# Operands of the causal mask product in mixer F: bf16 tiles in place of f32 tiles

### Which function is being tuned?

```python
def forgetting_attention(q, k, v, log_f):
    """Causal FoX attention. q,k,v: (B,H,S,hd); log_f: (B,H,S) float32 log forget gates."""
    B, H, S, hd = q.shape
    scale = hd ** -0.5
    c = jnp.cumsum(log_f, axis=-1)
    kpos = jnp.arange(S)

    def block(i):
        t0 = i * Q_BLOCK
        t = t0 + jnp.arange(Q_BLOCK)
        qb = lax.dynamic_slice_in_dim(q, t0, Q_BLOCK, axis=2)
        c_q = lax.dynamic_slice_in_dim(c, t0, Q_BLOCK, axis=2)
        s = (jnp.einsum('bhqd,bhkd->bhqk', qb, k).astype(jnp.float32) * scale
             + c_q[..., None] - c[:, :, None, :])
        s = jnp.where(kpos[None, :] <= t[:, None], s, NEG_INF)
        p = jax.nn.softmax(s, axis=-1).astype(v.dtype)
        return jnp.einsum('bhqk,bhkd->bhqd', p, v)
```

### What was edited?

The mask tile `future` is declared in bf16, and a second bf16 tile `unit` is filled with an identity by GpSimd at the start, after the other constants. The 16 mask products take `unit` and `future`; the accumulation into the f32 PSUM bank is as before. TensorE waits once, at the first unit of mixer F, until the eleventh constant is written.

```diff
-        future = sb("future", [P, P])
+
+        future = sb("future", [P, P], BF16)
+        unit = sb("unit", [P, P], BF16)
...
-        blank = ((ident, 0.0), (upto, 1.0), (before, 1.0), (future, 0.0), (power, -0.5))
+        blank = ((ident, 0.0), (upto, 1.0), (before, 1.0), (future, 0.0), (power, -0.5), (unit, 0.0))
...
-                    (future, ALU.is_ge, NEG, P - 1, -1, -1)):
+                    (future, ALU.is_ge, NEG, P - 1, -1, -1), (unit, ALU.not_equal, 1.0, 0, -1, 1)):
...
                     if m == F:
+                        if n == 16 * F:
+                            pe.wait_ge(s_const, 11)
                         for z in range(2):
-                            pe.matmul(sbank[(t + z) % 2][:, i * P:nk], ident[:], future[:], start=False,
+                            pe.matmul(sbank[(t + z) % 2][:, i * P:nk], unit[:], future[:], start=False,
                                       stop=True).then_inc(s_score, 1)
```

### Where does the old version spend its time?

How to read it: one execution, slowest core, us unless ns; L and a number is a source line. 1 busy time by engine, 2 the same in 40 slices (tenths; PEclk the granted TensorE clock), 3 DMA queues, 4 the chain that set the end, 5 groups by cost and what they waited for, 6 DMA issues and landing times.

```text
span 637.3 us, 7226 instructions
## 1 busy us (share of the span) xinstructions
PE 554.6 (87%) x2600; PEld 284.8 (45%) x2600; DVE 202.2 (32%) x640; ACT 143.5 (23%) x358; POOL 54.9 (9%) x84
## 2 busy tenths in 40 slices
PE   3999999999998999898999459998787888689774
PEld 1844447654675654444455325442222223235341
DVE  2212234245555541433658802130000000001146
ACT  3200132223332551323311212121100111111202
POOL 3100000000000000000000121211111111110103
PEclk9999999999999999999999679998888889799988
DMA  9999280200016001701100967999999999999983
GB/s 306 335 303 313 101 316 1 66 1 1 1 51 279 2 1 66 296 4 65 67 0 34 358 238 312 418 419 416 419 416 417 417 415 414 418 410 384 410 320 136
DMA packets 48610, 148.91 MB, mean 234 GB/s; under 512 B 9166, under 2 KB 21470, under 8 KB 40260
## 3 DMA queue, kind: packets, MB, share of 16 engines
q1 hardware_dynamic: 39756, 140.05, 56.6%
q0 software_dynamic: 4464, 8.10, 3.4%
q10 hardware_dynamic: 4360, 0.36, 0.6%
HBM read 140.36 MB, written 16.29 MB: 246 GB/s over the span
## 4 chain that ended last, share of the span: by engine, by line
PE 63%; DMA 24%; DVE 5%; issue 2%; ACT 2%; POOL 1%; SPq 1%; ACTq 0%; POOLq 0%; DVEq 0%
DMA ring<-in_w_up_dram 18%; PE bank_P L885 17%; PE bank_S L1064 10%; PE bank_P L982 8%; PE bank_P L896 6%; PE bank_S L924 4%; PE bank_T L939 3%; PE bank_O L959 2%; PE bank_P L889 2%; DMA h_scratch<-hrow 2%; PE bank_P L1116 2%; DMA ring<-y_scratch 1%; DMA y_scratch<-hrow,dest 1%; PE bank_O L1116 1%; PE bank_S L1061 1%
## 5 line engine op out<-in xcount | busy, mean ns | idle before, releaser
L1064 PE MATMUL bank_S<-ring,gb 128*64 128x512 f32 x416 | 105.2, 664 | 29.6 <-DMA ring<-in_w_up_dram 15.4
L885 PE MATMUL bank_P<-hT,ring 128*128 128x512 f32 x256 | 119.7, 601 | 0.0
L1064 PEld LDWEIGHTS bank_S<-ring,gb 128*64 128x64 f32 x416 | 33.1, 152 | 100.2 <-issue 100.2
L714 ACT ACTIVATE sc<-sc,negmax 128x128 f32<-128x128 f32 (+3 forms) x80 | 44.3, 554 | 102.7 <-DVE negmax L1386 102.6
L885 PEld LDWEIGHTS bank_P<-hT,ring 128*128 128x128 f32 x256 | 44.9, 190 | 46.0 <-issue 44.4
L1386 DVE CUSTOM_DVE_ANT_0 sc<-bank_S,gb 128x128 f32<-128x128 f32 (+3 forms) x80 | 36.3, 489 | 78.6 <-PE bank_S L924 37.7
L982 PE MATMUL bank_P<-ring,xo 128*128 128x512 f32 x128 | 59.2, 597 | 0.0
L1541 DVE COPY sc<-bank_S 128x256 f32<-128x256 f32 x16 | 6.8, 424 | 131.6 <-PE bank_S L1072 131.6
L896 PE MATMUL bank_P<-ring,hT 128*128 128x256 f32 x192 | 47.5, 392 | 0.7 <-ACT hT L663 0.7
L663 ACT ACTIVATE pt<-bank_T 128x128 f32<-128x128 f32 (+3 forms) x64 | 27.3, 429 | 64.6 <-PE bank_T L939 64.3
L896 PEld LDWEIGHTS bank_P<-ring,hT 128*128 128x128 f32 x192 | 35.7, 195 | 10.3 <-issue 5.1
(11 more groups left out here) (201 smaller groups left out, 547.3 us busy)
## 6 DMA issues: line engine op xcount, KB each, us to landing
ring<-in_w_gate_dram SPq DMA_DIRECT2D x30, 1024.0 KB, 14.8
ring<-in_w_up_dram SPq DMA_DIRECT2D x30, 1024.0 KB, 19.1
ring<-in_w_down_dram SPq DMA_DIRECT2D x30, 1024.0 KB, 22.2
ring<-in_w_in_dram SPq DMA_DIRECT2D x11, 1024.0 KB, 14.1
ring<-in_w_out_dram SPq DMA_DIRECT2D x4, 1024.0 KB, 6.8
y_scratch<-junk SPq DMA_DIRECT2D x1, 4096.0 KB, 16.7
ring<-y_scratch SPq DMA_DIRECT2D x8, 512.0 KB, 9.5
gb<-table_scratch SPq DMA_DIRECT2D x3, 1024.0 KB, 6.1
```

The lines of the kernel that those rows point to most:

```text
L714: act.activation(e, e, ACT.Exp, bias=negmax[:, t:t + 1], scale=-1.0, accum_out=lsum[:, t:t + 1]).then_inc(s_exp, 1)
L885: last = pe.matmul(o[:], w[:, step, (g % 2) * P:(g % 2 + 1) * P], hT[:, step, :], start=(step == 0), stop=(step == KC - 1))
L1064: last = pe.matmul(half_of(sbank[j], z), x_of(c), gate_up(b)[:, c, :, :], start=(c == 0), stop=(c == KC - 1))
```

### How long did it take before?

| what | value |
|---|---|
| median of 3 runs | 642.6 us |
| the profiled execution's own time | 639.0 us |
| its span | 637.3 us |
| TensorE busy, matmul / weight load | 554.6 us / 284.8 us |
| VectorE, ScalarE, GpSimd busy | 202.2, 143.5, 54.9 us |
| HBM traffic | 246 GB/s over the span |

### Did it help?

About level: a run takes 0.27% less time than it did.

The changed kernel takes 640.75 us (median of 14 runs, 637.21 to 643.27), the kernel before 642.68 us in the runs beside it (14 runs, 641.38 to 644.31). The ratio is 0.9973 with a 95% interval of 0.996 to 0.9986; taken of 642.68 us that is 0.9 to 2.6 us faster, most likely near 2 us.

The account below looks back on a forecast made before the run. The prediction took TensorE to bound mixer F (236 to 300 us). Savings of 4 x 0.44 + 3 x 0.3 = 2.7 us, and a few tenths from the second bank, led to 639.5 us, range 638.0 to 641.4 us.

Parts of the forecast that it names:

- mixer F is bound by TensorE: In mixer F, 236 to 300 us, TensorE is busy 11 to 12 of every 12 us, so savings there reach the end.
- The price of a block after the change: A block of bf16 mask products in mixer F takes 0.15 us, plus up to 0.1 us at the next f32 weight load.
- The term for these four blocks: Four mask blocks in mixer F where TensorE goes straight on, each 0.64 us before, save 0.4 to 0.49 us: 4 x 0.44.
- The term for the three blocks where VectorE waits: Three mask blocks in mixer F, 0.43 us each in the chain, save 3 x 0.3 us, and the second bank a few tenths.
- one of the eight blocks is not in the chain: Of mixer F's eight mask blocks, one is not in the chain of waits at all; it has no term in the gain.
- GpSimd's added fills at the start: At the kernel's start, two extra GpSimd fills of about 0.3 us each come well before its next job.
- the stage of the experts simply starts earlier: After 300 us the stage is TensorE's again and the expert stream starts on its end, so about 3 us sooner.
- The way to a slower end, through the granted clock of the expert stage: Shifted idle times lower the clock in two or three more expert steps: 5 us lost, near 644.5 us; chance of slower 0.03.

### Why was the prediction right in direction and range, and too high in the gain?

The main cause of the measured outcome: TensorE makes the 16 mask products of mixer F in bf16 with half the instructions and a shorter time each, on a path that runs through TensorE nearly everywhere, and this shortens mixer F by 2.26 us in the trace (113.59 to 111.33 us between the same two copies of VectorE). Between the two kernels that also had filler products (products whose result nobody reads, made while TensorE waits for the rows of the first experts) it was 2.28 us, and the rest of the kernel was then equally long. The measured gain, 1.9 us in the median with 0.9 to 2.6 us as interval, holds that value.

The forecast of 639.5 us stood on a gain of 3.1 us; measured were 640.75 us and 1.9. The time came out inside the stated range of 638.0 to 641.4 us. Step by step:

- That mixer F is bound by TensorE, so that TensorE's savings count: right. The blocks of mask products where TensorE goes straight on fell from 0.64 to 0.22 us in the chain of waits, and what came behind started earlier by as much, less 0.05 us in three of the four.
- The price of a block after the change, 0.15 to 0.25 us: right, 0.22. The parts that the forecast gave it, 0.024 us a product for the load and 0.05 for the columns, are not what makes it up: with each bf16 product made five times, a further product cost 0.055 us in all, and the other 0.11 us of a block are paid once, whatever number follows. With f32 it was 0.112 us for a further instruction and about 0.19 us once per block.
- The term for these four blocks, 4 x 0.44 = 1.76 us, was a little high: 0.42 in one and 0.37 in three, in which the next f32 group took 0.05 us more (3.49 us for 3.44), together 1.53 us. The forecast had named this cost and counted it in the price, but set the middle of the term too high.
- The term for the three blocks where VectorE waits, 3 x 0.3 us and a few tenths more from the second bank, was mis-sized: they gave 0.25 to 0.27 us each, 0.77 together, and nothing beyond. A lone bf16 product still takes 0.22 us until its result can be read, so VectorE's read starts 0.30 us after the product's start instead of 0.56; and the second bank came no earlier into the chain, since VectorE reads the banks one after the other and the second read waits for the first, not for TensorE.
- The sum of both terms is 1.53 + 0.77 = 2.3 us, where 3.1 was forecast. This is the step that missed: the mechanism and the path were right, and the size was about 0.8 us too high.
- That one of the eight blocks is not in the chain and saves nothing: right. TensorE's next wait for ScalarE behind it grew from 1.17 to 1.56 us, by about what the block became shorter, and the seven others already make up the 2.26 us.
- That GpSimd's added fills at the start cost nothing: right. With the fills alone, on a tile a quarter as wide, and f32 products, the kernel took 642.51 us, a ratio of 1.000 (0.9982 to 1.0019).
- That the stage of the experts simply starts earlier: right in the pair with filler, and nothing speaks against it in the other. The profile of the changed kernel seemed to contradict it, with a first expert step of 8.59 us for 7.52 us before. But in a kernel with f32 mask products, which differed from the one before only by the fill of the new tile and one wait for it, that step took 8.54 us, so the short step of the profile before belongs to that execution and not to the f32 products.
- The way to a slower end, through the granted clock of the expert stage, did not come. The clock does cost up to 2 us there, but the kernel without the change loses about as much: with filler products in the gap it took 641.1 us, where it takes 643.2 us without, and the changed one 639.5 us, where it takes 640.75.

The forecast looked for the clock's danger in the expert stage alone, and the record points to another place. TensorE's two waits ahead of the end of mixer F grew from 1.17 and 0.68 us to 1.56 and 0.84 us with the change, and its mean granted clock was 0.952 or less in 12 of 14 runs, against 15 of 46 of the kernel before. Both profiles with a fall of the clock near 303 us had such a mean, and the fall cost them 1.7 us each. If all the low means came from such falls, some 0.9 us of the 2.3 would go back on average (an estimate: 12/14 less 15/46, times 1.7 us). The measured gain of 0.9 to 2.6 us allows that as well as the full 2.3 us. So the size of the gain in a typical execution, and whether the change brings the falls, stay open; a trace of the changed kernel in a run with a low mean clock would tell.

### What carries over to other kernels?

A product whose operands are exact enough in bf16 cost a quarter of an f32 one where ten and more stood in a row (128 columns each), but a short group between f32 products also paid a share once that shrank less, from 0.19 to 0.11 us; price a block from rows of blocks of its own length, and test a price by making the product several times, not by dividing one block by its instructions. Where another engine waits for the result, count the time until the result can be read (0.56 to 0.30 us here), not TensorE's busy time. When the single runs spread by more than the effect, compare the time between two landmarks that both traces have; the span of one profile against another can be off by the whole gain, in either direction. Then look at the mean clock of all runs too: a pair of traces shows what one execution gained, and not what happens more often.

### What did the runs show of the hardware that was not expected?

- Further products into the same bank, 128 columns, at a granted clock of 1.00: 0.112 us per f32 instruction (two to a product) and 0.055 us per bf16 product, while the first ones of a block between other f32 work came to 0.16 and 0.11 us each.
- The clock fell right behind a stretch in which TensorE was busy 14 of 16 us. In two of seven profiles it was at the lower level for some 3.4 us near 303 us, and the routing products and the six output projection products there took 1.7 us longer in all; in a third, without the change, it was so near 194 us, also for 1.7 us. In other profiles idle times as long passed without a fall.
- After the gap ahead of the experts the clock rose 2.9 us after TensorE had resumed in one profile, and 5.0, 5.0, 5.3 and 6.3 us in the four others without filler (worked out from the means of 2 us windows); the first 32 expert products took from 7.52 to 9.18 us accordingly. The Trainium skill (TensorE: Matmul & The Clock Gate, "What's actually happening") says that the point of the change varies by 500 ns either way, with where the first product falls, and also between runs of one kernel. It varies here too, but by 3.4 us, and the measurement decides.
- Twelve instructions of idle work on TensorE, 8.0 us in a gap of 9, raised the clock before the rows came: from their landing to the start of the second expert step it took 10.0 us with them, and 12.0 and 10.95 us in the profiles of the changed kernel and the kernel before without them.
